# Attention stage of a hybrid encoder layer: one exponential over the logits of two key tiles, with rings of two and three double tiles

## The edit

A step now covers two key tiles. Two matmuls write the two banks of a double tile of logits, one exponential covers its 1024 columns, and eight value matmuls use the result. There are two double tiles of logits (four banks, as before) and three of weights (as many columns as before). The logits of step s wait for the exponential of step s-2; the products trail by two steps, not three. Counts and starting points are halved to fit.

```diff
-                NPL, NPT = 4, 6
-                ps_l = [ps3(f"ps_l{i}", [128, 512]) for i in range(NPL)]
+                NPL, NPT = 2, 3
+                ps_l = [ps3(f"ps_l{i}", [128, 2, 512]) for i in range(NPL)]
...
-                PT = [sb3(f"PT{i}", [128, 512], BF16) for i in range(NPT)]
+                PT = [sb3(f"PT{i}", [128, 2, 512], BF16) for i in range(NPT)]
...
-                N_IT = 4 * 8 * NT
-                STEPS = N_IT + 32
+                N_IT = 4 * 8 * NT // 2
+                STEPS = N_IT + 16
...
                             if step >= NPL:
                                 T.wait_ge(a_E, step - NPL + 1)
-                            T.matmul(ps_l[step % NPL][:], lhsT=KT[:, h, tk(kt)], rhs=QT[:, h, qsl(qc)], start=True, stop=True).then_inc(p_L, 1)
-                        i = step - 3
+                            for k2 in range(2):
+                                ins = T.matmul(ps_l[step % NPL][:, k2, :], lhsT=KT[:, h, tk(2 * kt + k2)], rhs=QT[:, h, qsl(qc)], start=True, stop=True)
+                            ins.then_inc(p_L, 1)
+                        i = step - 2
                         if 0 <= i < N_IT:
                             qc, h, kt = split(i)
-                            hh = i // NT
+                            hh = i // 8
                             T.wait_ge(a_E, i + 1)
                             if kt == 0 and hh >= 2:
                                 T.wait_ge(v_att, hh - 1)
-                            for qt in range(4):
-
-                                ins = T.matmul(ps_o[hh % 2][:, qt, 0:65], lhsT=PT[i % NPT][:, tk(qt)], rhs=Vt[:, kt, h, :],
-                                               start=kt == 0 and qt == 0, stop=kt == NT - 1 and qt == 3, skip_group_check=True)
+                            for k2 in range(2):
+                                for qt in range(4):
+
+                                    ins = T.matmul(ps_o[hh % 2][:, qt, 0:65], lhsT=PT[i % NPT][:, k2, tk(qt)], rhs=Vt[:, 2 * kt + k2, h, :],
+                                                   start=kt == 0 and k2 == 0 and qt == 0, stop=kt == 7 and k2 == 1 and qt == 3, skip_group_check=True)
                             ins.then_inc(p_PV, 1)
-                        qc = at(step, 152, 128, 4)
+                        qc = at(step, 76, 64, 4)
...
-                        qc = at(step, 150, 128, 4)
+                        qc = at(step, 75, 64, 4)
...
-                        V.wait_ge(p_PV, 16 * (hh + 1))
+                        V.wait_ge(p_PV, 8 * (hh + 1))
```

More of the change, by code:

```diff
@@ L427, in split @@
                 def split(i):
-                    return i // 128, i // 16 % 8, i % 16
+                    return i // 64, i // 8 % 8, i % 8
                 def pe2():
```

## What the kernel has to compute

```python
def attend(qb):
    logits = jnp.einsum('bqhd,bkhd->bhqk', qb, k).astype(jnp.float32) * scale
    p = jax.nn.softmax(logits, axis=-1).astype(v.dtype)
    return jnp.einsum('bhqk,bkhd->bqhd', p, v)
...
attn = rms_norm(attn, attn_out_norm_g)
```

## The kernel as it stood

| what | value |
|---|---|
| median of 3 runs | 1422.14 us (1420.42 to 1443.77) |
| profiled execution, its time | 1421.13 us |
| span of its slowest core | 1420.1 us (cores 1415.6 to 1420.1) |
| mean granted TensorE clock of the cores | 0.888 to 0.891 of full speed |
| TensorE / ScalarE busy over the span | 79% / 47% |
| exponentials (L472) | 512, first start 258.0, last start 522.8 us |
| 350 to 400 us: TensorE / ScalarE busy | 49.34 / 50.00 us of 50 |

### Profiler output for the unedited kernel

The page is one execution under the profiler, slowest core; times in us unless marked ns, Lnnn a source line. Parts: engine busy times, 40 slices in busy tenths (PEclk is TensorE's granted clock), DMA queues, the critical chain, the costliest instruction groups (busy, mean ns, idle before and its releaser), DMA issues.

```text
span 1420.1 us, 24707 instructions; the slowest of 8 cores (1415.6 to 1420.1 us)
## 1 busy us (share of the span) xinstructions
PE 1115.8 (79%) x7858; PEld 562.8 (40%) x7858; DVE 543.4 (38%) x925; ACT 661.0 (47%) x1513; POOL 331.8 (23%) x462
## 2 busy tenths in 40 slices
PE   2454443899999975799787432897999999999998
PEld 1232222444444432344477210343444444444444
DVE  2445445102021122132278665352514515426326
ACT  5656534798989972212389444363021121120220
POOL 2233233100000004000135543003252251341331
PEclk9777776799999997899899655898999999999999
DMA  7110000000000007000210000744222213113005
GB/s 164 45 45 30 1 1 1 1 2 2 2 2 3 2 1 90 1 1 0 38 24 3 1 1 0 163 122 72 30 47 43 31 30 60 31 30 56 5 1 237
DMA packets 26075, 50.42 MB, mean 36 GB/s; under 512 B 3040, under 2 KB 13536, under 8 KB 25952
## 3 DMA queue, kind: packets, MB, share of 16 engines
q0 software_dynamic: 18608, 23.56, 11.2%
q1 hardware_dynamic: 7344, 25.28, 5.4%
HBM read 64.01 MB, written 8.39 MB: 51 GB/s over the span
## 4 chain that ended last, share of the span: by engine, by line
PE 65%; DVE 9%; issue 9%; ACT 9%; POOL 4%; DMA 2%; DVEq 1%; ACTq 0%; POOLq 0%; SPq 0%
PE p_psU L1116 16%; PE p_psD L1128 16%; PE p_ps_o L449 8%; PE p_ps_l L439 7%; PE p_psX L626 4%; PE p_psA L220 3%; PE p_psC L617 2%; ACT s_PT L472 2%; PE p_psZ L584 2%; POOL s_yg L971 2%; DVE s_x L1057 1%; DMA s_xt<-x 1%; ACT s_scr L1040 1%; DVE s_ssh L323 1%; ACT s_scr L876 1%
## 5 line engine op out<-in xcount | busy, mean ns | idle before, releaser
L1146 DVE TENSOR_TENSOR s_x<-s_x,p_psD 128x512 f32<-128x512 f32 x256 | 175.7, 688 | 270.3 <-PE p_psD L1128 267.8
L472 ACT ACTIVATE s_PT<-p_ps_l 128x512 bf16<-128x512 f32 x512 | 253.7, 961 | 10.8 <-PE p_ps_l L439 9.9
L1137 ACT ACTIVATE s_rl<-p_psU 128x512 bf16<-128x512 f32 x128 | 76.5, 598 | 344.3 <-PE p_psU L1116 340.3
L1116 PE MATMUL p_psU<-s_hT,s_wup 128*128 128x512 bf16 x1024 | 225.0, 382 | 1.6 <-DVE s_hT L1052 1.6
L1128 PE MATMUL p_psD<-s_wdn,s_actT 128*128 128x512 bf16 x1024 | 222.3, 379 | 0.0
L439 PE MATMUL p_ps_l<-s_QT,s_KT 96*128 96x512 bf16 x512 | 198.3, 390 | 1.2 <-DVE s_QT L309 1.2
L1103 POOL TENSOR_TENSOR s_actT<-s_rl 128x512 bf16<-128x512 bf16 x128 | 132.9, 1038 | 122.8 <-ACT s_rl L1137 117.9
L449 PEld LDWEIGHTS p_ps_o<-s_Vt,s_PT 128*128 128x128 bf16 x2048 | 101.2, 98 | 135.2 <-issue 133.3
L449 PE MATMUL p_ps_o<-s_Vt,s_PT 128*128 128x65 bf16 x2048 | 148.0, 195 | 3.8 <-ACT s_PT L472 1.5
L1116 PEld LDWEIGHTS p_psU<-s_hT,s_wup 128*128 128x128 bf16 x1024 | 100.9, 99 | 124.4 <-issue 5.5
L1128 PEld LDWEIGHTS p_psD<-s_wdn,s_actT 128*128 128x128 bf16 x1024 | 100.1, 98 | 121.0
(11 more groups left out here) (204 smaller groups left out, 1548.6 us busy)
## 6 DMA issues: line engine op xcount, KB each, us to landing
s_xt<-x SPq DMA_DIRECT2D x32, 512.0 KB, 4.1
s_wup<-w_up POOLq DMA_DIRECT2D x8, 1024.0 KB, 9.1
s_wdn<-w_dn POOLq DMA_DIRECT2D x8, 1024.0 KB, 8.9
out<-s_x SPq DMA_DIRECT2D x16, 512.0 KB, 2.7
s_wB<-w_in POOLq DMA_DIRECT2D x8, 256.0 KB, 13.2
s_wo<-w_out POOLq DMA_DIRECT2D x8, 256.0 KB, 10.1
s_wB<-w_in POOLq DMA_DIRECT2D x8, 128.0 KB, 6.1
s_wA<-w_in POOLq DMA_DIRECT2D x8, 104.0 KB, 9.7
```

Source lines behind the costliest of these rows:

```text
L472: A.activation(PT[i % NPT][:], ps_l[i % NPL][:], AF.Exp, scale=scale).then_inc(a_E, 1)
L1116: ins = T.matmul(psU[iu % 4][:], lhsT=wup[sl][:, dc, tk(fc)], rhs=hT[:, dc, tb * 512:(tb + 1) * 512], start=dc == 0, stop=dc == 7)
L1137: A.activation(rl[iu % 2][:], psU[iu % 4][:], AF.Relu).then_inc(a_rl, 1)
L1146: V.tensor_tensor(x1[:, t, cs], x1[:, t, cs], psD[n % 4][:], ALU.add).then_inc(v_acc, 1)
```

## Measured

The edit hardly moved the run time (-0.43%).

The changed kernel takes 1415.21 us (median of 6 runs) against 1422.55 us in the same comparison; the ratio is 0.9957 with a 95% interval of 0.9943 to 0.9972, so 6 us or 0.43% faster. The forecast was 1406 us, 1391 to 1422: the time lies inside the range and on the side that was forecast, but the gain is 6 us and not 16.

The account below looks back on a forecast made before the run. The prediction took ScalarE to bound the stage wherever TensorE runs at full clock. From 1422 us it took 19 us for halving the exponentials and gave back 3 us: 1406 us, range 1391 to 1422.

Parts of the forecast that it names:

- its step of 0.49 us: Attention stage before the change, TensorE at full clock: ScalarE sets the pace, logits starting 0.49 us apart.
- Low-clock steps: Steps with TensorE's clock low: 0.64 us apart, TensorE the limit, some 40 of 512, gaining nothing from the change.
- The turnaround: Next logits wait for an earlier exponential: about 0.6 us plus two semaphores under 0.90 us; 3 us, including start, end, borders.
- The fixed part of an exponential: Time of a ScalarE step that isn't columns: 0.08 us, saved in each of about 235 double steps, 19 us.
- Start, end and chunk borders: Coarser start, end and chunk borders of the stage: a cost, within the 3 us given back.
- Slower by a falling clock: TensorE's clock falls for half the double steps: 118 take 1.28 us, 45 us more, about 1451 us; slower by over 2% 0.06.

## Looking back

### Why the prediction was right or wrong

**The main cause.** Measured from end to end, two exponentials of 512 columns take 2 x 0.490 = 0.980 us, and one of 1024 columns could take 0.917 us. That is 0.063 us a double step, 16 us in 255 of them. The ring of two double tiles takes 0.039 us of it back, 10 us in all: exponential 1.02 + wait 0.15 + two logits matmuls 0.59 + wait 0.15 = 1.91 us for two double steps, 0.956 us each. The 0.024 us that are left make 6 us, and 6 us were measured. With a third double tile, whose banks the transposes had used, the pace was 0.917 us and the kernel took 1408.2 us, in spite of longer stops at the chunk borders; the same ring with two narrow exponentials took 1421.9 us. One more logits matmul in the loop of two made the changed kernel 24 us slower (1439.3 us), and one fewer made it 12 us faster (1403.1 us) and gave 0.917 us again.

**That ScalarE bounds the kernel before, but for some low-clock steps, was right, and so was its step of 0.49 us.** 484 of 511 distances between the ends of exponentials are 0.490 us to within 0.005. The same 512-column exponentials in a deeper ring kept 0.490 us and the time of before (ratio 1.0002). Low-clock steps were fewer than the 40 that the prediction took: 18 distances are near 0.65 us, which alone would have made its gain larger.

**The turnaround was mis-sized, and this is the step that failed.** The prediction saw it: the next logits start only when the exponential before the running one has ended, two matmuls take 0.6 us, two semaphores come on top, "under a running exponential of 0.90 us". It allowed 3 us for it, with start, end and borders; it cost 10. From the end of an exponential to the next one on the same buffer 0.15 + 0.59 + 0.15 = 0.89 us pass, and that was held against the whole time of the exponential in between. But the buffer comes free only 1.02 us after its exponential started, when the next one, which starts about 0.92 us after it, has been running for 0.10 us. The right sum is start to start of the same buffer, 1.02 + 0.89 = 1.91 us, against two steps of ScalarE, 1.83 us. It misses by 0.08 us in two steps, and 255 times 0.039 us is 10 us.

**The fixed part of an exponential was put too high.** The prediction took 0.80 ns a column from two rows, 598 ns for 512 and 802 ns for 768 columns, which are of two different instructions. Hence it had 0.08 us of fixed part, 0.90 us for a double step and 19 us of gain. For the exponential itself the further 512 columns cost 0.917 - 0.490 = 0.427 us or 0.83 ns a column, so the fixed part is 0.063 us and the gain 16 us. The shortest records of the two widths, 591 and 1017 ns (first number after the colon), differ by 426 ns, the same within a nanosecond:

```profile
L472 ACT ACTIVATE s_PT<-p_ps_l x512: 591/1029/1158, 258.0 to 522.8; 128x512 bf16<-128x512 f32 x171
```

```profile
L475 ACT ACTIVATE s_PT<-p_ps_l x256: 1017/1024/1025, 259.1 to 516.1; 128x1024 bf16<-128x1024 f32 x128
```

The Trainium skill, ScalarE: Activation LUTs, under "What ACT_TABLE_LOAD costs", has one element per cycle and lane at 1.2 GHz, which is 0.833 ns. The trace agrees with it, by the 0.427 us for 512 columns. The Trainium skill, Perfetto Trace Analysis, under "Optimizing Scalar/DVE Operations", has about 51 ns of engine-busy overhead for ScalarE on PSUM. Worked out from these two, an estimate is 0.478 us for 512 and 0.904 us for 1024 columns. The trace has these as distances between starts while exponentials queue, but what ScalarE sustains is 0.490 and 0.917 us, 12 to 13 ns more, and the measurement decides.

**Start, end and chunk borders cost about nothing.** The prediction had them as a cost. Time above the steady pace was 14.7 us in the kernel before and 13.2 us on six cores or 15.0 on two in the changed one. The transposes took 3.1 or 1.3 us less: TensorE's clock fell to its low level three times in this stage of the kernel before (13.7 us in all, after the start) and once in the changed one, on six of its cores. The start took 0.4 us more, and ordinary steps 1.2 us more. With the transposes left out, the kernel before took 1406.3 us and the changed one 1400.2 and 1401.3 us, so their 5 to 6 us do not come from there. With the terms as measured the prediction's sum is 1422 - 16 + 10 = 1416 us, against 1415.2.

**Slower by a falling clock did not come.** The prediction's strongest case had the clock low for half of the double steps. The windows of the changed kernel (us, busy of each engine, granted clock, DMA) show full clock through long stretches in which TensorE is busy for 84 to 86% and not 93% or more as before:

```profile
350.00:400.00 50.00, 42.94 (x518) 25.84 (x515) 7.30 (x23) 49.74 (x55) 0.00 (x0) 1.00 0.01 1
400.00:450.00 50.00, 42.23 (x508) 25.74 (x509) 7.31 (x20) 47.05 (x50) 0.00 (x0) 1.00 0.01 1
450.00:500.00 50.00, 41.82 (x507) 25.47 (x506) 10.34 (x28) 47.13 (x52) 0.00 (x0) 1.00 0.01 2
```

Open are three things: why starts of queued exponentials come 0.478 us apart while their ends come every 0.490 us; where the 1.2 us in ordinary steps of the changed kernel come from, nearly all of it in five double steps that take 0.24 to 0.32 us longer; and up to 2 us between the difference of the stage and that of the whole kernel, whose stages behind this one are the same program.

### What to carry to other kernels

Merging instructions at constant buffer space halves the number of buffers, and that is a cost of its own: sum the loop from the start of an instruction through its end, the release, the refill and the next start on the same buffer, and divide by the number of buffers. Take the end from the record of an instruction that did not queue (1.02 us here) and not from the pace (0.917 us). Read the pace from ends, or over a whole period such as a head, and not from the most common distance between starts: here that gave 0.478 us where 0.490 us was sustained, and over 512 steps that difference is as large as the whole gain. An alternating beat and waits at every second step are the signature of such a loop.

### What the runs showed of the hardware

- One exponential reads 1024 columns from two PSUM banks at a steady 0.917 us, against 0.490 us for 512 columns in one bank. The second bank's 512 columns cost 0.427 us.
- In the changed kernel about 0.15 us pass from the end of an exponential to the start of the matmul that waits for it, and about 0.15 us back.
- Recorded starts of queued exponentials can run ahead of what ScalarE sustains: 0.478 us apart for 512 columns and 0.904 us for 1024, with records that grow by 0.012 to 0.013 us each, while the ends are 0.490 and 0.917 us apart.
- In the stage with three double tiles TensorE's clock was at its low level for 6.8 us after each stop at a chunk border, although matmuls were being issued again; in the changed kernel it stayed high at two of three borders on six cores.
